# Placing the large arena behind the rings in SBUF and folding two row buffers into it, in a two-block float32 transformer kernel

**Profile.** The page is one execution under the profiler, slowest core; times in us unless marked ns, Lnnn a source line. Parts: engine busy times, 40 slices in busy tenths (PEclk is TensorE's granted clock), DMA queues, the critical chain, the costliest instruction groups (busy, mean ns, idle before and its releaser), DMA issues.

```text
span 2348.5 us, 31291 instructions
## 1 busy us (share of the span) xinstructions
PE 2329.7 (99%) x12708; PEld 1951.0 (83%) x12708; DVE 1498.8 (64%) x1943; ACT 1128.9 (48%) x1425; POOL 295.3 (13%) x455
## 2 busy tenths in 40 slices
PE   9999999999999999999999999999999999999998
PEld 7887889888888888888888888888888888888887
DVE  6887858787755656555555766555556756555565
ACT  6636446554554444444444464445434455344444
POOL 0100001210011111110011133200003330000000
PEclk9999999999999999999999999999999999999999
DMA  9643446654656665665666576755447665665664
GB/s 298 204 145 124 137 153 213 213 191 164 222 192 204 206 204 197 201 205 192 208 199 200 179 250 215 227 168 179 162 145 240 215 208 187 216 215 198 203 244 143
DMA packets 258543, 461.86 MB, mean 197 GB/s; under 512 B 13408, under 2 KB 78560, under 8 KB 256096
## 3 DMA queue, kind: packets, MB, share of 16 engines
q1 hardware_dynamic: 241984, 423.65, 55.1%
q0 software_dynamic: 15840, 35.68, 4.7%
q10 hardware_dynamic: 576, 0.53, 0.1%
HBM read 435.16 MB, written 14.68 MB: 192 GB/s over the span
## 4 chain that ended last, share of the span: by engine, by line
PE 92%; DVE 5%; ACT 2%; issue 1%; DMA 0%; SPq 0%; ACTq 0%; DVEq 0%
PE pp L712 25%; PE pp L714 25%; PE pp L713 25%; PE pp L740 7%; PE pp L742 3%; DVE ringL L2078 1%; DVE AR L2648 1%; PE ps L1331 1%; PE ps L1345 1%; PE ps L669 1%; ACT ringH L1419 1%; PE ps L860 0%; DMA raw<-in_w_in 0%; PE pp L747 0%; PE pp L748 0%
## 5 line engine op out<-in xcount | busy, mean ns | idle before, releaser
L2078 DVE TENSOR_TENSOR ringL<-raw,ringH 128x1024 fp32r<-128x1024 f32 x779 | 965.1, 1247 | 630.4 <-ACT ringH L1419 628.5
L1419 ACT CAST ringH<-raw 128x1024 fp32r<-128x1024 f32 x779 | 814.2, 1049 | 950.1 <-PE pp L714 844.4
L712 PE MATMUL pp<-ringH,nS 128*128 128x512 f32 x1376 | 542.7, 394 | 0.0
L714 PE MATMUL pp<-ringH,nS 128*128 128x512 f32 x1376 | 536.4, 390 | 0.0
L713 PE MATMUL pp<-ringL,nS 128*128 128x512 f32 x1376 | 535.9, 389 | 0.0
L740 PE MATMUL pp<-nS,ringH 128*128 128x512 f32 x992 | 321.6, 406 | 5.2 <-DVE ringL L2072 2.9
L714 PEld LDWEIGHTS pp<-ringH,nS 128*128 128x128 f32 x1376 | 258.3, 188 | 54.4
L712 PEld LDWEIGHTS pp<-ringH,nS 128*128 128x128 f32 x1376 | 258.5, 188 | 52.5 <-issue 0.2
L713 PEld LDWEIGHTS pp<-ringL,nS 128*128 128x128 f32 x1376 | 258.6, 188 | 51.5
L537 POOL DMA_DIRECT2D AR<-AR x304 | 160.6, 548 | 954.7 <-DVE AR L2141 510.2
L712 PE MATMUL pp<-ringH,xS 128*128 128x512 f32 x704 | 274.5, 390 | 0.0
(11 more groups left out here) (414 smaller groups left out, 2023.9 us busy)
## 6 DMA issues: line engine op xcount, KB each, us to landing
raw<-in_w_in SPq DMA_DIRECT2D x189, 1024.0 KB, 5.2
raw<-in_ffn_w_gate SPq DMA_DIRECT2D x44, 1024.0 KB, 5.4
raw<-in_ffn_w_up SPq DMA_DIRECT2D x44, 1024.0 KB, 5.2
raw<-in_ffn_w_down SPq DMA_DIRECT2D x44, 1024.0 KB, 5.0
raw<-in_w_out SPq DMA_DIRECT2D x32, 1024.0 KB, 5.2
raw<-in_w_mem_kv SPq DMA_DIRECT2D x16, 1024.0 KB, 5.5
AR<-AR POOLq DMA_DIRECT2D x304, 32.0 KB, 4.9
raw<-in_w_proj_a SPq DMA_DIRECT2D x8, 1024.0 KB, 6.2
```

The lines of the kernel that those rows point to most:

```text
L712: mm(o, XH[:, ts(j)], WH, first, False)
L714: t_of[0] = mm(o, XL[:, ts(j)], WH, False, last)
L1419: e.copy(ringH[:, h % NSPL, 0:nh * cols], raw[:, u % NRAW, h0 * cols:(h0 + nh) * cols]).then_inc(*hi.tick(h))
L2078: tt2(ringL[:, h % NSPL, o], raw[:, u % NRAW, h0 * cols:(h0 + nh) * cols], ringH[:, h % NSPL, o].bitcast(F32), SUB).then_inc(*lo.tick(h))
```

**Starting point.**

| | us | share of the span |
|---|---|---|
| time, median of 3 runs (2349.94 to 2350.34) | 2350.07 | |
| time of the profiled execution | 2350.34 | |
| its span | 2348.5 | |
| PE (TensorE matmul) busy | 2329.7 | 99% |
| PEld (weight load) busy | 1951.0 | 83% |
| DVE (VectorE) busy | 1498.8 | 64% |
| ACT (ScalarE) busy | 1128.9 | 48% |
| POOL (GpSimd) busy | 295.3 | 13% |

**Computes.**

```python
def reference(x, attn_norm, w_in, ..., norm_final_g_2):
    x = first_block(x, attn_norm, w_in, ..., final_norm)
    return second_block(x, mem_2, norm_in_g_2, ..., norm_final_g_2)

def second_block(x, mem, ...):
    mem_n = rms_norm(mem, norm_mem_g)
    for layer in range(DEPTH):
        h = rms_norm(x, norm_in_g[layer])
        proj = jnp.einsum('bsd,de->bse', h, w_in[layer])
        ...
        merged = (g_a * jnp.einsum('bse,ed->bsd', ya, w_proj_a[layer])
                  + g_b * jnp.einsum('bse,ed->bsd', yb, w_proj_b[layer])
                  + g_m * jnp.einsum('bse,ed->bsd', ym, w_proj_m[layer]))
        x = x + jnp.einsum('bsd,de->bse', merged, w_out[layer])
    return rms_norm(x, norm_final_g)
```

**Modification.** The arena `AR` is allocated last instead of right behind `nS`, so that `ringH`, `ringL`, `raw` and the constants lie below it. Its size is now what is left of SBUF instead of a fixed 25,600 elements a partition. `rxb` loses its own tensor and `rmb` its region between the rows of the RWKV mixer and the scratch; both now lie in the scratch region, behind its first 9,728 elements, and `cb` (masks of the RWKV solver) behind them. `SC`, no longer rounded up to 512 elements, is 13,904 instead of 14,336, and everything placed from it moves along, `x_dim`, `mem_dim`, `XG` and `xS` among it. No instruction, wait or size of an operation is edited.

```diff
         nS = sb("nS", [128, 16, 2, T], F32R)
-        NAR = 25600
-        base = nc.sbuf_base
-        AR = sb("AR", [128, NAR])
-        off0 = base
         ringH = sb("ringH", [128, NSPL, 1024], F32R)
         ringL = sb("ringL", [128, NSPL, 1024], F32R)
         raw = sb("raw", [128, NRAW, 2048])
...
         w2s = sb("w2s", [128, 512])
-        rxb = sb("rxb", [128, T])[:, :]
+        base = nc.sbuf_base
+        NAR = ((nc.sbuf_usable_end - base) // 4 - 8) // 8 * 8
+        AR = sb("AR", [128, NAR])
+        off0 = nc.sbuf_base - NAR * 4
...
-        FILL = (RU + 14 * RW_ + 7) // 8 * 8
-        SC = (FILL + T + 511) // 512 * 512
+        SC = (RU + 14 * RW_ + 7) // 8 * 8
...
-        assert XBo >= 8704 and XBo + 4096 <= FILL and FILL + T <= SC and SGo >= SC + 9728 + 512, (XBo, SC, NAR)
+        assert XBo >= 8704 and XBo + 4096 <= SC and SGo >= SC + 9728 + 2 * T + 512, (XBo, SC, NAR)
...
-        rmb = v2(FILL, T)
+        rxb, rmb = v2(SC + 9728, T), v2(SC + 9728 + T, T)
...
-        cb = v3(SC + 9728, 8, 64)
+        cb = v3(SC + 9728 + 2 * T, 8, 64)
```

**Effect.** Change in run time: +0.55%.

The changed kernel takes 2363.19 us, the kernel before 2350.31 us beside it: ratio 1.0055, 95% interval 1.0045 to 1.0065. It is slower by 12.9 us. Its profiled execution has a span of 2361.6 us, 13.1 us more than before, and the same 31,291 instructions.

A forecast was written before the change was run, and what follows sets the result against it. The prediction took TensorE to bound the kernel; with 0 us removed and 0 us added on its path, and other engines' changes lost in slack, it forecast no change: 2350 us, range 2346 to 2354 us.

The forecast's parts named there:

- TensorE bounds the kernel, and the engines that feed it have slack: TensorE 92% of the last-ending chain, busy 1000 us from 500 to 1500 us; ScalarE's casts into `ringH` idle 844.4 us.
- Only the start of the kernel is sensitive: First 60 us, TensorE idle 4.8 us, DMA share 0.91: shifted landings could move the end about 1 us either way.
- Nothing is added on TensorE's path, as a matmul's time depends on operation, shape and engine: TensorE's path: only addresses move and no row shows a cost of tile place, so 0 us removed, 0 us added.
- The rival named for a slower kernel: Main matmuls meet more writes: 397 ns for 394, adding 16 us, 2366 us; chance of slower by over 0.2%: 0.10.
- The 12 ns between the 406 ns of the group with rings as weights and the 394 ns of its like could be a matter of addresses: If they vanished for 992 matmuls, 12 us faster, near 2338 us; chance of faster by over 0.2%: 0.12.

**Why the prediction was wrong.**

The prediction was 2350 us, no change, in a range of 2346 to 2354 us, with a chance of 0.10 that the kernel gets slower by over 0.2%. The measured time is 2363.19 us, 12.9 us or 0.55% more than before.

- **TensorE bounds the kernel, and the engines that feed it have slack: right.** PE is 92% of the chain that ended last before and after, and is busy in all of the time from 500 to 1500 us. ScalarE's casts and VectorE's subtractions kept their lengths (1050 and 1246 ns) and only waited longer.
- **Only the start of the kernel is sensitive: wrong.** The first 60 us held, 298 matmuls against 296. The loss came later, where every matmul counts: the matmuls with `xS` and `hS` as weights run between 627 and 1360 us, those with `yS` between 1980 and 2266 us.
- **Nothing is added on TensorE's path, as a matmul's time depends on operation, shape and engine: wrong, and this is the step that failed.** A sum over operations removed or added has no term for a change of addresses, yet 12,708 matmuls run back to back, and 0.5% on them is 12 us. Measured, 2112 matmuls with weights in `xS` have a pitch 2.24 ns longer, 1056 with `hS` 5.56 ns and 480 with `yS` 5.80 ns: 4.7 + 5.9 + 2.8 = 13.4 us, against 12.9 us of slowdown. The rows could not have shown it: in the kernel before, the weights and the rings all begin at 128 modulo 512 B, so every group shows the one cheap case. That the matmuls looked independent of the tile was a sign of equal phases (the same address modulo 256 B), not of addresses that do not matter.
- **The rival named for a slower kernel, that the rings' new places make the main matmuls meet more writes of ScalarE, VectorE or the DMA, at 2366 us: right in that placement acts through reads of SBUF, wrong in the partner and in which matmuls.** The rings' place against `nS` stayed harmless (389 to 394 ns as before); the arena's place against the rings was not. With everything moved by 128 B the kernel took 2349.46 us, with the rings and what follows them moved by 128 B it took 2396.81 us, and there eleven steps in a row, with every other engine and the DMA idle, had a mean pitch of 232.5 ns against 226.6 before. That 2366 us lies near the measured 2363 us is luck: the rival put 3 ns on every matmul, while in fact 3648 of 12,708 took 2.2 to 5.8 ns more.
- **The 12 ns between the 406 ns of the group with rings as weights and the 394 ns of its like could be a matter of addresses: not borne out.** It took 404 ns in the changed kernel, 402 ns with shifted rings, and 403 ns with everything shifted, where the tiles kept their distances.

**The main cause.** While a float32r matmul streams 512 columns of a ring, TensorE reads the next weights, 128 columns, from `nS`, `hS`, `yS` or `xS`. Where both addresses are equal modulo 256 B, a matmul follows the last after 227 ns; with 64, 128 or 192 B between them it follows after 229 to 233 ns. The change put the arena at 125,696 B, 128 B out of phase with the rings (behind `csg` and `gcol`, tiles of 32 and 96 B), and `SC` at an offset that leaves `xS` out of phase by 192 B. With a gap of 384 B before the arena and `SC` rounded to 512 B, and nothing else, the changed kernel took 2349.81 us, ratio 0.9998 (0.9989 to 1.0008) to the kernel before: the whole slowdown is the phase. The new order of the tiles, the larger arena and the merged `rxb` and `rmb` together are worth nothing that can be measured.

The Trainium skill, "SBUF — State Buffer", section "Who interferes with whom", gives TensorE two independent read ports, one for the moving operand and one for the weights, and says that PE never waits on anyone. The trace agrees in part: the two reads do run at the same time, and other engines are not what slows them. It differs in that the two are not independent in speed: 227 ns from matmul to matmul in phase, up to 233 ns out of phase. The measurement decides.

The Trainium skill, "TensorE: Matmul & The Clock Gate", section "Step-by-step: what each phase is for", puts a gap of about 216 ns (measured there 215.7) on back-to-back matmuls of 512 columns with a warm array. The trace lies above it: the float32r stream here, with a weight load before each matmul and a granted clock of 1.00, has 227 ns at its best.

What stays open: why the pair costs more. The records of the weight loads in the groups that slowed down kept their mean of 188 to 189 ns, so they do not show which of the two reads gives way. The same difference of 128 B modulo 256 B gave 232.3 ns in the changed kernel and 233.3 ns with the rings shifted, where it is 128 and 384 B modulo 512 B, so the difference modulo 256 B does not give the exact cost. That a difference of 256 B is free rests on one execution, with 1536 matmuls in it. Steps under 64 B, other data types and other column counts weren't tried. Nor is it explained why the groups with the rings as weights and `nS` moving did not slow down when the rings were shifted by 128 B.

**What to carry to other kernels.**

Where TensorE runs float32r matmuls of 512 columns back to back, place the weights and the moving operand so that their addresses are equal modulo 256 B, and check this whenever an allocation in front of either changes: a single odd-sized tile moves everything behind it. This was measured with the rings moving; in the groups where the rings were the weights a difference of 128 B cost nothing, so look at the groups of the profile before and after. When a change only moves tiles, work out the addresses of the operands that are read together before and after, and ask which rows of the profile could have shown a difference; if all operands share one phase, none could. Group matmuls by the tile of the weights: unchanged counts with a few ns more in some groups only is the mark of this.

**What was not expected of the hardware.**

- The two reads of TensorE disturb each other by phase: 226.7 to 227.1 ns from matmul to matmul at a difference of 0 or 256 B, 229.0 ns at 192, 232.3 to 233.4 at 128, 233.3 at 64.
- The disturbance is periodic to within 2 ns: over seven matmuls (233, 231, 231, 229, 230, 232, 241 ns) or two (229, 238 ns) at a difference of 128 B, over three (232, 226, 229 ns) at 192 B, over two (231, 236 ns) at 64 B.
- A gap of 128 B in front of the rings costs 46.4 us of 2350.37 us, 2.0%; the same gap in front of everything costs nothing (ratio 0.9997).
